# Gaps of 16 bytes behind the weight pieces and of 32 bytes behind the feature tiles

## The diff under test

Each 512-column piece of `w_hi` and `w_lo` is followed by 4 unused elements, so pieces lie 2064 bytes apart and slots 4128. Each feature tile of `xa_hi` and `xa_lo` is followed by 8 unused elements, so tiles lie 1056 bytes apart. 128 bytes are skipped behind each weight ring, which puts `w_lo` 256 bytes beyond `w_hi` modulo 512, and the starts of `xa` and `xb` where they were modulo 512; `hid` is aligned to `w_hi` as before. The copies that fill the rings write, and the matmuls read, through the new pitch; granules narrower than 512 columns stay packed. The scratch of dynamic DMAs is set to 8192 bytes, for room.

```diff
--- before.py
+++ after.py
@@ -20,6 +20,8 @@
 NC = 512
 RAW_SLOTS = 8
 HL_SLOTS = 4
+W_PIECE = NC + 4
+X_ROW = T + 8
 LAG = 3
 PP_AT = 8
 
@@ -159,10 +161,13 @@
             return at(name, shape, dt, offset), offset
 
         raw, _ = own("raw", [P, RAW_SLOTS, 2 * NC], F32, RAW_SLOTS * 4096)
-        w_hi, w_hi_at = own("w_hi", [P, HL_SLOTS, 2 * NC], F32R, HL_SLOTS * 4096)
-        w_lo, _ = own("w_lo", [P, HL_SLOTS, 2 * NC], F32R, HL_SLOTS * 4096)
-        xa_hi, xa_at = own("xa_hi", [P, 16, T], F32R, 16384)
-        xa_lo, _ = own("xa_lo", [P, 16, T], F32R, 16384)
+        w_hi, w_hi_at = own("w_hi", [P, HL_SLOTS, 2 * W_PIECE], F32R, HL_SLOTS * 8 * W_PIECE)
+        used_to[0] += 128
+        w_lo, _ = own("w_lo", [P, HL_SLOTS, 2 * W_PIECE], F32R, HL_SLOTS * 8 * W_PIECE)
+        used_to[0] += 128
+        xa_rows_hi, xa_at = own("xa_hi", [P, 16, X_ROW], F32R, 16 * 4 * X_ROW)
+        xa_rows_lo, _ = own("xa_lo", [P, 16, X_ROW], F32R, 16 * 4 * X_ROW)
+        xa_hi, xa_lo = xa_rows_hi[:, :, 0:T], xa_rows_lo[:, :, 0:T]
         xb_hi, xb_at = own("xb_hi", [P, 16, T], F32R, 16384)
         xb_lo, _ = own("xb_lo", [P, 16, T], F32R, 16384)
         H, h_at = own("H", [P, 2, D], F32, 16384)
@@ -221,7 +226,7 @@
         pT_hi = at("pT_hi", [P, 2, T], F32R, hid_at + 20 * 1024)
         pT_lo = at("pT_lo", [P, 2, T], F32R, hid_at + 24576 + 20 * 1024)
         pT_raw = at("pT_raw", [P, 2, T], F32, hid_at + 20 * 1024 + 2048)
-        PPJ = at("PPJ", [P, 4, 2, NC], F32, xa_at)
+        PPJ = at("PPJ", [P, 4, 4 * X_ROW], F32, xa_at)[:, :, 0:2 * NC].rearrange("p n (t c) -> p n t c", t=2)
         fn_bc = at("fn_bc", [P, D], F32, hid_at + 24576)
 
         o = phase
@@ -558,6 +563,22 @@
 
             return w_hi[:, hl, 0:32 * w].rearrange("p (k two c) -> p k two c", two=2, c=w)[:, :, part, :]
 
+        def pieces(ring, job, hl, kc):
+
+            if job.w != NC:
+                return ring[:, hl, 0:kc * job.w]
+            return ring[:, hl, :].rearrange("p (k n) -> p k n", n=W_PIECE)[:, 0:kc, 0:NC]
+
+        def raw_pieces(job, slot, kc):
+
+            own = raw[:, slot, 0:kc * job.w]
+            return own if job.w != NC else own.rearrange("p (k n) -> p k n", n=NC)
+
+        def piece_of(ring, job, hl, kk):
+
+            first = kk * (W_PIECE if job.w == NC else job.w)
+            return ring[:, hl, first:first + job.w]
+
         def raw_narrow(w, slot):
 
             return raw[:, slot, 0:16 * w].rearrange("p (k c) -> p k c", k=16)
@@ -796,7 +817,7 @@
                 if narrow(job, j):
                     nc.scalar.copy(beside(narrow(job, j), hl, 0), raw_narrow(narrow(job, j), slot)).then_inc(hi_ready, 1)
                     return
-                nc.scalar.copy(w_hi[:, hl, 0:kc * job.w], raw[:, slot, 0:kc * job.w]).then_inc(hi_ready, 1)
+                nc.scalar.copy(pieces(w_hi, job, hl, kc), raw_pieces(job, slot, kc)).then_inc(hi_ready, 1)
 
             def xt_high(name, n, k_of, scale, full):
 
@@ -1260,8 +1281,8 @@
                     to = pool_bank(j)
                     for t in range(2):
                         for kk in range(kc):
-                            hi = w_hi[:, hl, kk * w:(kk + 1) * w]
-                            lo = w_lo[:, hl, kk * w:(kk + 1) * w]
+                            hi = piece_of(w_hi, job, hl, kk)
+                            lo = piece_of(w_lo, job, hl, kk)
                             xh = xt_part(job, 0, k0 + kk)[:, t * P:(t + 1) * P]
                             xl = xt_part(job, 1, k0 + kk)[:, t * P:(t + 1) * P]
                             nc.tensor.matmul(to[:, t * w:(t + 1) * w], xh, hi, start=(kk == 0), stop=False)
@@ -1274,8 +1295,8 @@
                 to = mx[0] if is_lr(job, j) else a[0]
                 for kk in range(kc):
                     k = k0 + kk
-                    hi = w_hi[:, hl, kk * w:(kk + 1) * w]
-                    lo = w_lo[:, hl, kk * w:(kk + 1) * w]
+                    if not narrow(job, j):
+                        hi, lo = piece_of(w_hi, job, hl, kk), piece_of(w_lo, job, hl, kk)
                     first = j == 0 and kk == 0
                     last = j == (8 if job is JOBS[0] else job.G - 1) and kk == kc - 1
                     if is_pp(job, j):
@@ -1325,10 +1346,10 @@
                 pairs = [(kk, t) for kk in range(kc) for t in range(2)]
 
                 def hi(kk):
-                    return w_hi[:, hl, kk * NC:(kk + 1) * NC]
+                    return piece_of(w_hi, job, hl, kk)
 
                 def lo(kk):
-                    return w_lo[:, hl, kk * NC:(kk + 1) * NC]
+                    return piece_of(w_lo, job, hl, kk)
 
                 def x(part, kk, t):
                     return xt_part(job, part, k0 + kk)[:, t * P:(t + 1) * P]
@@ -1681,8 +1702,8 @@
                     nc.vector.tensor_tensor(beside(w, hl, 1), raw_narrow(w, slot), beside(w, hl, 0).bitcast(F32),
                                             ALU.subtract).then_inc(lo_ready, 1)
                     return
-                nc.vector.tensor_tensor(w_lo[:, hl, 0:kc * job.w], raw[:, slot, 0:kc * job.w],
-                                        w_hi[:, hl, 0:kc * job.w].bitcast(F32), ALU.subtract) \
+                nc.vector.tensor_tensor(pieces(w_lo, job, hl, kc), raw_pieces(job, slot, kc),
+                                        pieces(w_hi, job, hl, kc).bitcast(F32), ALU.subtract) \
                     .then_inc(lo_ready, 1)
 
             def xt_low(name, n, k_of, scale, full):
@@ -2513,7 +2534,7 @@
     import concourse.bacc as bacc
     from concourse.bass_utils import run_bass_kernel_spmd
 
-    nc = bacc.Bacc("TRN2", target_bir_lowering=False, num_devices=1)
+    nc = bacc.Bacc("TRN2", target_bir_lowering=False, num_devices=1, dynamic_dma_scratch_size=8192)
     arrays, args = {}, []
     for name in _INS:
         a = np.ascontiguousarray(inputs[name])
```

## What the kernel has to compute

```python
proj = jnp.einsum('btd,de->bte', hn, w_in)              # 2048 -> 6176
h = h + swiglu(rmsnorm(h, ffn_norm[i]), ffn_w_in[i], ffn_w_out[i])   # 2048 -> 11264, 5632 -> 2048
gate = jax.nn.sigmoid(jnp.einsum('btd,de->bte', rmsnorm(h, ple_norm[i]), ple_w_gate[i]))
...
proj = jnp.einsum('bsd,de->bse', h, w_in[l])            # 2048 -> 16400
br_a = jnp.einsum('bsc,cd->bsd', y_a, w_proj_mlstm[l])
br_b = jnp.einsum('bsc,cd->bsd', y_b, w_proj_pool[l])
merged = jax.nn.sigmoid(g_a) * br_a + jax.nn.sigmoid(g_b) * br_b
out = jnp.einsum('bsd,de->bse', merged, w_out[l])
```

## Baseline

| | before |
|---|---|
| median of 3 runs | 2201.25 us |
| span of the profiled execution | 2201.1 us |
| TensorE matmul busy | 2192.0 us (100%), 9954 matmuls |
| TensorE weight load busy | 1821.8 us (83%) |
| VectorE busy | 1575.2 us (72%) |
| ScalarE busy | 1082.4 us (49%) |
| DMA, mean | 188 GB/s |
| chain that ended last | TensorE 99% of it |

### Its profile

One profiled execution on the slowest core, in us unless ns is written; L12 is line 12 of the kernel. 1 busy time (PEld: TensorE's weight loads), 2 busy tenths in 40 slices (PEclk: granted clock), 3 DMA queues, 4 the chain that ended last, 5 costly groups with the idle time before them and its releaser, 6 DMA issues.

```text
span 2201.1 us, 27733 instructions
## 1 busy us (share of the span) xinstructions
PE 2192.0 (100%) x9954; PEld 1821.8 (83%) x9954; DVE 1575.2 (72%) x2395; ACT 1082.4 (49%) x1369; POOL 19.8 (1%) x41
## 2 busy tenths in 40 slices
PE   9999999999999999999999999999999999999998
PEld 8888888888888888888888888888888888888887
DVE  6887888876776457777788846889455559645875
ACT  5565554544444334444446645555445555443443
POOL 0000000000000000000000000000000000000000
PEclk9999999999999999999999999999999999999999
DMA  8654566666666666666666656666655556666663
GB/s 271 185 167 119 174 200 192 196 195 194 191 193 196 194 191 191 196 191 195 183 216 200 202 152 192 182 195 182 202 177 171 170 163 206 196 194 210 191 192 114
DMA packets 282925, 413.96 MB, mean 188 GB/s; under 512 B 21071, under 2 KB 145883, under 8 KB 282299
## 3 DMA queue, kind: packets, MB, share of 16 engines
q1 hardware_dynamic: 281806, 408.55, 61.4%
q10 hardware_dynamic: 1008, 3.94, 0.5%
HBM read 410.33 MB, written 2.10 MB: 187 GB/s over the span
## 4 chain that ended last, share of the span: by engine, by line
PE 99%; DMA 0%; issue 0%; DVE 0%; ACT 0%; SPq 0%; DVEq 0%; POOLq 0%; POOL 0%
PE acc L1312 31%; PE acc L1314 31%; PE acc L1313 31%; PE mx L1492 1%; PE mx L1533 0%; PE tp L1360 0%; DMA raw<-in_gla_w_in 0%; PE tp L1505 0%; PE tp L1507 0%; PE tp L1506 0%; PE mx L1289 0%; PE mx L1291 0%; PE mx L1290 0%; PE mx L1470 0%; PE acc L1339 0%
## 5 line engine op out<-in xcount | busy, mean ns | idle before, releaser
L1684 DVE TENSOR_TENSOR w_lo<-raw,w_hi 128x1024 fp32r<-128x1024 f32 (+1 forms) x769 | 935.2, 1220 | 523.6 <-ACT w_hi L799 519.8
L799 ACT CAST w_hi<-raw 128x1024 fp32r<-128x1024 f32 (+1 forms) x769 | 802.9, 1046 | 912.7 <-PE acc L1314 897.5
L1312 PE MATMUL acc<-w_hi,xa_hi 128*128 128x512 f32 x2228 | 875.1, 393 | 0.0
L1314 PE MATMUL acc<-w_hi,xa_lo 128*128 128x512 f32 x2228 | 867.5, 389 | 0.0
L1313 PE MATMUL acc<-w_lo,xa_hi 128*128 128x512 f32 x2228 | 867.0, 389 | 0.0
L1314 PEld LDWEIGHTS acc<-w_hi,xa_lo 128*128 128x128 f32 x2228 | 418.2, 188 | 88.1
L1312 PEld LDWEIGHTS acc<-w_hi,xa_hi 128*128 128x128 f32 x2228 | 418.5, 188 | 84.7
L1313 PEld LDWEIGHTS acc<-w_lo,xa_hi 128*128 128x128 f32 x2228 | 418.5, 188 | 84.5
L1312 PE MATMUL acc<-w_hi,xb_hi 128*128 128x512 f32 x384 | 149.6, 390 | 0.0
L1314 PE MATMUL acc<-w_hi,xb_lo 128*128 128x512 f32 x384 | 149.4, 389 | 0.0
L1313 PE MATMUL acc<-w_lo,xb_hi 128*128 128x512 f32 x384 | 149.4, 389 | 0.0
(11 more groups left out here) (313 smaller groups left out, 1245.9 us busy)
## 6 DMA issues: line engine op xcount, KB each, us to landing
raw<-in_w_in SPq DMA_DIRECT2D x192, 512.0 KB, 3.7
raw<-in_ffn_w_in SPq DMA_DIRECT2D x352, 256.0 KB, 2.9
raw<-in_gla_w_in SPq DMA_DIRECT2D x95, 512.0 KB, 4.0
raw<-in_ffn_w_out SPq DMA_DIRECT2D x88, 512.0 KB, 3.7
raw<-in_w_in SPq DMA_DIRECT2D x128, 256.0 KB, 3.0
raw<-in_gla_w_out SPq DMA_DIRECT2D x32, 512.0 KB, 4.1
raw<-in_ple_w_gate SPq DMA_DIRECT2D x32, 512.0 KB, 4.1
raw<-in_w_proj_mlstm SPq DMA_DIRECT2D x32, 512.0 KB, 3.7
```

The source lines that it names most:

```text
L799: nc.scalar.copy(w_hi[:, hl, 0:kc * job.w], raw[:, slot, 0:kc * job.w]).then_inc(hi_ready, 1)
L1312: nc.tensor.matmul(a[t][:, 0:w], xh, hi, start=first, stop=False)
L1314: ins = nc.tensor.matmul(a[t][:, 0:w], xl, hi, start=False, stop=last)
L1684: nc.vector.tensor_tensor(w_lo[:, hl, 0:kc * job.w], raw[:, slot, 0:kc * job.w], w_hi[:, hl, 0:kc * job.w].bitcast(F32), ALU.subtract) \
```

## Measured

The kernel now needs 2.0% more time.

The change makes the kernel slower: 2245.95 us (median of 4 runs, 2245.48 to 2246.51) against 2201.16 us, a ratio of 1.0202 with a 95% interval of 1.019 to 1.0214. The range of the prediction ended at 2226.

What follows compares the result with a forecast made beforehand. TensorE's matmul pace was taken to bound the kernel: from 2201 us, a quarter of the 13 ns excess, 3.3 ns on 9,170 matmuls, saves 30 us, giving 2171; predicted 2172 us, range 2125 to 2226.

Steps and rivals of the forecast that it cites:

- TensorE sets the end, and the changed copies are off the path: Whole kernel: TensorE busy without idle; splits of 1046 and 1220 ns per granule hide behind its 2.7 us.
- The pace depends on the relative address of the moving stream and the load beside it: Large matmuls: 226 ns against 213.3, excess read as moving stream and weight load hindering each other in SBUF by relative address.
- About a quarter of the excess goes, 30 us: Some 9,170 large matmuls: spread addresses save 3.3 of 13 ns each, 30 us, giving 2171 us.
- the strongest way to the other side: Large products: distance zero is already best, spreading adds yb's 2.5 ns on average, 2224 us; chance of slower 0.36.
- the slow side: Outcome slower by over 0.2%, chance 0.36; priced at 2.5 ns per large matmul, 2224 us.

## Afterwards

### Why the prediction was wrong

**The main cause.** The gaps take the matmuls out of the relative placement at which they ran fastest, of all those measured. Before, the activation tile that is loaded as weights and the weight piece that moves meanwhile stood 0 bytes apart modulo 256, in every product from `xa`, `xb` and `hid` (the activations of the hidden layer), and a matmul of 512 columns took 226.7 ns from start to start. With gaps, the distance wanders in steps of 16 and 32 bytes, and the mean is 231.8 to 232.4 ns in all four buffers. The differences by buffer, times their 9084 matmuls, make 44.6 us; the kernel lost 44.8. Three runs show that it is the distance. With no gaps and all these addresses moved together by 32 bytes, so that every distance stayed, the kernel took 2201.1 us. With gaps behind the feature tiles of xa alone (2239.5 us), products from xa took 232.6 ns, while those from xb and hid, with the same rings and instructions, kept 226.8 and 226.7. And without any gap, but with xa, xb and hid moved as wholes by 32, 128 and 192 bytes against the weight rings, their products took 233.3, 232.4 and 228.9 ns, and the kernel 2252.6 us.

**"TensorE sets the end, and the changed copies are off the path": right.** The splits took 1219 and 1044 ns after the change against 1220 and 1046 before, and TensorE's waits stayed at 2.0 us in all. With the new code and the smaller scratch but no gaps, and everything moved 32 bytes on, the kernel took 2201.1 us.

**"The pace depends on the relative address of the moving stream and the load beside it": right.** The forecast had it from the products with yb, the pooling branch's activations, and from those with V, both placed differently and both slower. The run with all addresses moved together by 32 bytes (2201.1 us) speaks against absolute addresses. The notion of the period was off: the forecast counted modulo 512, but with w_lo alone displaced by 256 bytes, and so one matmul of three at distance 256, the kernel took 2201.5 us, ratio 1.0001, so 0 and 256 act as the same place. Since 128 doesn't (232.4 ns), no smaller power of two is the period. That the two reads hinder each other in the SBUF fits this, but what exactly collides there no run shows.

The Trainium skill, page "SBUF — State Buffer", section "A bandwidth-pool intuition that's wrong (but worth ruling out)", gives TensorE a second, independent read port for weight loads. Read as it stands, that leaves the placement of the two operands without effect; the measured 226.7 against 233.3 ns, at equal shapes and clock, says that it has one.

**"About a quarter of the excess goes, 30 us": this is the step that failed.** The forecast took the 13 ns by which an interval exceeds 213.3 ns (512 columns at 2.4 GHz) for a loss by coincidence of addresses, which spreading would thin out by 3.3 ns for each matmul. The runs showed a rise of 4.8 to 5.4 ns instead. Nothing in the trace before supported that sign, and nothing measured stood behind the quarter. That trace showed three distances, 0, 192 and 64 modulo 256, at 226.7, 229 and 233 ns; zero was the best of them, and spreading could only leave it. The prediction said this itself, as the strongest way to the other side, and gave it 0.36. It should have been the likeliest case: the only measured points lay on one side, and the gain was put on distances that it did not show. Measured since, 32 (233.3 ns) and 128 (232.4) are no better, and a distance that wanders gives about 232. That any of the 13 ns can be had back no run shows.

**The price on the slow side was too low as well.** It was put at yb's 2.5 ns, or 2224 us. That figure isn't quite what the rows give: 229.3 less 226.1 ns is 3.2 ns there, and 228.9 less 226.7 over whole stages is 2.2. Measured are 4.8 to 5.4 ns in the large buffers. yb was the milder of the two cases at hand; the products with V stood at 233 ns, 6.6 above. Partial cancelling doesn't save the pace either. With gaps of 32 bytes behind both pieces and tiles, so that five matmuls of six stood at distance 0 and one at 32, the later products from xa took 229.7 ns instead of 226.7. The slow intervals begin at that one matmul (235 ns) and outlast it, in a tile whose own distances are the same; that it alone causes them isn't shown.

The Trainium skill, page "TensorE: Matmul & The Clock Gate", section "Back-to-back issue gap", gives N / 2.4 + 2.5 ns as the isolated gap of a single matmul, which is 216 ns for 512 columns, and about 131 ns for a sustained stream of weight loads and matmuls. This kernel's best stretches take 226.7 ns, some 11 ns above the first figure and far above the second. What the 11 ns are is open; no run here went below 226.7 in a stretch, and whether another distance does hasn't been measured.

### What to carry to other kernels

Where TensorE is busy all the time, read its pace from start to start, by buffer, and set it beside where the loaded tile and the moving piece lie relative to each other: in this kernel 0 modulo 256 bytes gave 226.7 ns for 512 columns of float32r and other places up to 233.3. Choose pitches and bases so that this distance holds also at the step to the next tile: where one matmul in six was off it, by the layout with both kinds of gaps, all took 3 ns more on average. And when a trace already has the new state of affairs in a few corners, take the sign of the forecast from them.

### What the hardware showed that was not expected

- Moving one operand's buffer by 32 bytes, with no other change for its products, costs 6.6 ns or 2.9% of each matmul of 512 columns (226.7 to 233.3 ns); moving both by 32 bytes costs nothing.
- The price of wandering doesn't add up: the gaps behind the weight pieces cost 45.5 us alone, those behind the feature tiles 38.1, and both together 44.8. On xa they give 232.0, 232.6 and 231.8 ns.
- At a constant distance of 192 two paces are possible. The products from yb took 228.9 ns before. With gaps in xa alone their distance and ring were untouched, but they took 233.3 from end to end of the stage. All 64 instructions of the third line there:

```profile
L1333 PE MATMUL acc<-w_hi,yb_lo x64: 392/397/398, 2009.0 to 2053.1; 128*128 128x512 f32 x64
```

  63 intervals of three in 44.1 us are 233.3 ns, against 228.9 before. What differs is the products that ran just before, at 226.7 ns in the one kernel and at about 232.6 in the other, and that yb lies 1024 bytes further on. If the latter doesn't matter, which no run tests alone, the pace is a pattern that the engine falls into and keeps. In the same run, xb at distance 0 was at 226.8 ns although it followed slow products.
- A disturbance echoes. In the kernel before, where the products from xa resume after a foreign one, the median intervals after the first are 231, 231, 235, 227.5, 231, 231 ns (90 cases), and 227 from the next on.
- With a wandering distance, single intervals lie between 224 and 243 ns, and in the products from w_lo and w_hi with the same distances they come in the same order in hid and in xb: by place in the ring they repeat within 1 ns over hid and over the last stage on xb, so they are set by the placement, not by chance.
